# One product order for all gate/up blocks of a decoder step: A12's product before the second weight sum's

## The edit

All blocks use the order that only the first block of each FFN had. P2 (A12's product) moves from sixth to third place, ahead of P6 (the product of the second weight sum, S2); P6, G1 and V1 move back by one place. The count by which other engines wait for a step (`past`) follows the new order. Waits, operations and data stay as they were.

```diff
-STEPS = ("P1", "P5", "P6", "G1", "V1", "P2", "P7", "G2", "V2", "P4", "P3")
-STEPS0 = ("P1", "P5", "P2", "P6", "G1", "V1", "P7", "G2", "V2", "P4", "P3")
+STEPS = ("P1", "P5", "P2", "P6", "G1", "V1", "P7", "G2", "V2", "P4", "P3")
...
 def past(B, step):
-    return NSTEP * B + (STEPS if B % FT else STEPS0).index(step) + 1
+    return NSTEP * B + STEPS.index(step) + 1
...
-                for name in STEPS if b else STEPS0:
+                for name in STEPS:
```

## The program it belongs to

```python
D_MODEL = 1024; D_FF = 2816          # 22 tiles of 128 columns
def swiglu(h, wg, wu, wd):
    return (jax.nn.silu(h @ wg) * (h @ wu)) @ wd
...
        x = x + swiglu(rmsnorm(x, p["ffn_norm"][layer]), p["ffn_w_gate"][layer],
                       p["ffn_w_up"][layer], p["ffn_w_down"][layer])
```

## The kernel as it stood

| | before |
|---|---|
| time, median of 3 runs (lowest, highest) | 2431.46 us (2429.26, 2432.09) |
| profiled execution: its own time, its span | 2430.99 us, 2429.0 us |
| TensorE busy (matmuls) | 2353.9 us, 97% of the span |
| VectorE, ScalarE, GpSimd busy | 62%, 31%, 35% |
| chain that ended last: TensorE, VectorE | 80%, 12% |
| of it the three matmul lines of the block (L2370, L2373, L2374) | 12% each |
| granted TensorE clock, mean share of full speed | 0.992 |

### Profiler output for the unedited kernel

The page is one execution under the profiler, slowest core; times in us unless marked ns, Lnnn a source line. Parts: engine busy times, 40 slices in busy tenths (PEclk is TensorE's granted clock), DMA queues, the critical chain, the costliest instruction groups (busy, mean ns, idle before and its releaser), DMA issues.

```text
span 2429.0 us, 40635 instructions
## 1 busy us (share of the span) xinstructions
PE 2353.9 (97%) x16326; PEld 2278.1 (94%) x16326; DVE 1508.6 (62%) x2499; ACT 750.5 (31%) x1440; POOL 843.3 (35%) x557
## 2 busy tenths in 40 slices
PE   7889999999999999999999999999999999999998
PEld 6789999999999999999999766699999999999997
DVE  9993257555555577775524677766755555557766
ACT  4442134333333200031100367753433333320003
POOL 0003325544445443332332000043554444444431
PEclk9999999999999999999999999999999999999999
DMA  3155101221222422212255545210222222242212
GB/s 125 39 138 174 52 18 63 86 71 71 72 76 79 166 93 83 86 53 88 88 175 183 149 141 148 72 39 18 70 79 79 79 71 71 75 159 105 79 62 70
DMA packets 107540, 221.41 MB, mean 91 GB/s; under 512 B 35802, under 2 KB 59866, under 8 KB 107362
## 3 DMA queue, kind: packets, MB, share of 16 engines
q1 hardware_dynamic: 94130, 179.95, 23.2%
q10 hardware_dynamic: 13232, 38.94, 4.3%
HBM read 171.79 MB, written 44.71 MB: 89 GB/s over the span
## 4 chain that ended last, share of the span: by engine, by line
PE 80%; DVE 12%; issue 3%; DMA 2%; ACT 2%; POOL 1%; SPq 0%; DVEq 0%; ACTq 0%; POOLq 0%
PE pair L2116 42%; PE pair L2370 12%; PE pair L2373 12%; PE pair L2374 12%; DMA kpg<-cache_k 1%; PE pair L2605 1%; DVE nmx L1964 1%; DVE act_lo L1441 1%; DVE kpg L1360 1%; DMA zn<-zblk 1%; DVE Vp L1360 1%; DVE acc L1360 1%; DVE Vp L1782 1%; PE pair L2284 1%; DVE wmix L1994 0%
## 5 line engine op out<-in xcount | busy, mean ns | idle before, releaser
L2370 PE MATMUL pair<-act_hi,w_hi 128*128 128x344 f32 x1408 | 449.8, 319 | 3.5 <-DVE act_lo L1441 2.8
L2374 PE MATMUL pair<-act_hi,w_lo 128*128 128x344 f32 x1408 | 450.1, 320 | 0.0
L2373 PE MATMUL pair<-act_lo,w_hi 128*128 128x344 f32 x1408 | 449.9, 320 | 0.0
L2116 PE MATMUL pair<-act_hi,w_hi 128*128 128x344 f32 x1152 | 371.9, 323 | 4.9 <-DVE stage L1564 2.2
L2116 PE MATMUL pair<-act_hi,w_lo 128*128 128x344 f32 x1152 | 368.8, 320 | 0.0
L728 POOL CAST w_hi<-w_raw 128x1024 fp32r<-128x1024 f32 x90 | 115.3, 1282 | 729.6 <-issue 312.8
L2116 PE MATMUL pair<-act_lo,w_hi 128*128 128x344 f32 x1152 | 368.6, 320 | 0.0
L1360 DVE TENSOR_TENSOR X<-X,pair 128x344 f32<-128x344 f32 x528 | 253.2, 508 | 150.5 <-PE pair L2116 150.4
L2116 PE MATMUL pair<-hid_hi,w_hi 128*128 128x344 f32 x1056 | 338.2, 320 | 1.2 <-POOL w_lo L731 1.2
L2116 PE MATMUL pair<-hid_lo,w_hi 128*128 128x344 f32 x1056 | 338.4, 320 | 0.0
L2116 PE MATMUL pair<-hid_hi,w_lo 128*128 128x344 f32 x1056 | 338.0, 320 | 0.0
(11 more groups left out here) (308 smaller groups left out, 4203.7 us busy)
## 6 DMA issues: line engine op xcount, KB each, us to landing
w_raw<-w SPq DMA_DIRECT2D x180, 512.0 KB, 3.9
hid_raw<-hid SPq DMA_DIRECT2D x20, 1032.0 KB, 5.6
hid<-gate ACTq DMA_DIRECT2D x22, 516.0 KB, 2.7
hid<-gate_odd ACTq DMA_DIRECT2D x22, 516.0 KB, 2.6
kpg<-cache_k SPq DMA_DIRECT2D x16, 512.0 KB, 6.6
vpg<-cache_v SPq DMA_DIRECT2D x16, 512.0 KB, 6.3
qd<-qt SPq DMA_DIRECT2D x28, 256.0 KB, 5.1
ublk<-x_b SPq DMA_DIRECT2D x8, 576.0 KB, 7.7
```

What stands on the lines that cost most here:

```text
L2116: return t_.matmul(out, lhsT, rhs, start=start, stop=stop)
L2370: ins = t_.matmul(out, wh, rhs[k][0], start=first and k == 0, stop=False, skip_group_check=True)
L2373: t_.matmul(out, wh, rhs[k][1], start=False, stop=False, skip_group_check=True)
L2374: last = t_.matmul(out, wl, rhs[k][0], start=False, stop=k == HK - 1, skip_group_check=True)
```

## Measured

New time over old: 1.0049, so close to no change.

| | before | after |
|---|---|---|
| time, median of 5 runs (lowest, highest) | 2431.15 us (2427.0, 2432.09) | 2442.29 us (2440.64, 2445.49) |
| ratio after / before, 95% interval | | 1.0049 (1.0038 to 1.0059) |
| profiled execution: its own time, its span | 2430.99 us, 2429.0 us | 2440.64 us, 2438.8 us |
| TensorE busy (matmuls) | 2353.9 us, 97% | 2356.4 us, 97% |
| granted TensorE clock, mean share of full speed | 0.992 | 0.990 |

What follows compares the result with a forecast made beforehand. TensorE was taken to set the pace, with 132 matmuls per settled block running without a wait. Two FFNs at 5.5 - 1.5 = 4.0 us each add 8.0 us to 2431.46, giving 2439.5 us, range 2436.0 to 2442.0.

Steps and rivals of the forecast that it cites:

- Settled blocks: Settled blocks of each FFN: P1's copy ends at 563.19, P2 would start at 564.06, 0.9 us to spare, so no change.
- The later start of the hidden-row split: Last block: the hidden-row split starts later but has slack, so it should cost nothing.
- In the second block P2 waits 5.5 us for the copy: Second block of each FFN: TensorE waits from 396.10 to about 401.6 us for ScalarE's copy of P1, 5.5 us.
- The wait of 1.50 us behind VectorE's eviction goes: Second block of each FFN: P4's wait of 1.50 us behind VectorE's eviction of P7 should vanish.
- 4.0 us per FFN in sum: Second block of each FFN: 5.5 us of new wait less 1.5 us of vanished wait, net 4.0 us slower.
- The way to not slower: Second block: copy comes 5.5 us earlier, only two 1.50 us waits go, about 2428.5 us; chances within 0.2% 0.10, faster 0.04.

## Afterwards

### Why the prediction was right in its mechanism and short in its size

The main cause: in the second block of each FFN TensorE stands still for 5.33 us in front of P2, until ScalarE has copied P1's result out of the bank that P2 adds to, and then works on at half its clock for some 4 and 6 us. The wait, less one of 1.50 us that went, cost 3.83 us per FFN, and the low clock behind it 1.9 and 2.7 us. With the new order in the second block alone the kernel took 2443.95 us, like the full change (2442.29 us); with the old order in blocks 2 to 4 and the new one in all later ones it took 2429.98 us, like the kernel before (2430.64 us beside it).

- *Settled blocks, which follow the first few of an FFN, lose nothing.* Right, but for a trace: their copy still ends 0.9 us before P2 starts, and the 18 last blocks of each FFN in the new order cost 0.10 and 0.14 us together. The later start of the hidden-row split, which was to cost nothing, lies in these blocks.
- *In the second block P2 waits 5.5 us for the copy.* Right: TensorE idled 5.33 us, in both FFNs (5.49 us counted from P2's due start, as the forecast did). The copy is late there since ScalarE works through its program in order, and the SiLU ahead of it waits for VectorE, which is behind with the first block's results (the SiLU starts at 399.08 us, the copy at 399.99). With the copy taken ahead of that SiLU, into a buffer of its own, it ran at 392.13 us and the wait was gone. The Trainium skill says the same of the order in "PSUM — Partial Sum Buffer", section "Engine vs sequencer instructions": the ScalarE queue is strictly first in, first out. This trace agrees: ScalarE idled 5.38 us in front of the SiLU with the copy behind it. The order is not the whole cause: VectorE reads the first block's result in `tmp` until 396.36 us, so in that buffer the copy could not have run before; what the order alone costs was not tried.
- *The wait of 1.50 us behind VectorE's eviction goes.* Right: it is in neither FFN of after, and it comes back (1.49 us) as soon as P2 no longer waits.
- *4.0 us per FFN in sum.* This term was mis-sized, and it is the step that failed: I took a wait to cost only its length and put nothing for TensorE's pace behind it. The stretch from the first block's end to the down projection grew by 5.87 and 6.63 us, 2.04 and 2.80 us more than 5.33 - 1.50 = 3.83. TensorE came out of the wait at a granted clock of 0.50; counted by the starts of its matmuls the slow pace cost 1.9 and 2.7 us. With 32 matmuls put into the wait, whose results are overwritten, it kept 1.00, P2 started less than 0.1 us earlier, and the stretches shrank by 2.01 and 2.73 us, to 3.86 and 3.90 us over before. So of the 12.50 us lost in these stretches 7.66 are waits, some 4.6 the low clock that follows them, and the last 0.2 the settled blocks. That the idling lowered the clock, and not the weight transfers of the same moments, this run shows too: the transfers kept 0.78 of the DMA engines' time busy, at a clock of 1.00.
- *Predicted 2439.5 us, from 2436.0 to 2442.0.* The measured 2442.29 us lies just above. The 4.6 us of the low clock are larger than the 2.5 us that the range had left above its middle. That the total came so near the range is in part luck: the stretches grew by 12.5 us, the medians differ by 11.1 us, and in the profiled pair the rest of the kernel was 2.7 us shorter.
- *The way to not slower: ScalarE's backlog eases with the new order, and its copy comes 5.5 us earlier.* It did not: the copy came 10.65 us after P3's start in the first block (389.34 to 399.99), as before (390.36 to 401.03, 10.67 us). The backlog is the first block's, and its order was not changed.

The rows of before that the forecast went by did not warn of the clock: the waits in the blocks are 1.50 us at most, and the clock reads 1.00 behind them. But the trace of before did, early in the same execution. These are two stops of TensorE in front of 32 matmuls of one form, and a window behind each:

```profile
42.19 3.62 PE L2116 MATMUL pair<-ublk,RT 128*64 128x128 f32 x32 [4.13 <-DVE ublk L1360]
...
63.87 1.97 PE L2116 MATMUL pair<-ublk,RT 128*64 128x128 f32 x32 [1.81 <-DVE tw L1360]
...
43.20:44.20 1.00, 1.00 (x14) 1.00 (x12) 0.96 (x4) 0.00 (x0) 0.00 (x0) 0.50 0.06 16
...
64.00:66.00 2.00, 2.00 (x34) 1.83 (x34) 1.97 (x5) 1.99 (x2) 0.00 (x0) 1.00 0.04 8
```

Behind the wait of 4.13 us the clock reads 0.50, and the matmuls take 1.65 us longer than behind the wait of 1.81 us. The forecast wait of 5.5 us was longer than either, so a price of some such size belonged in the sum, or at least in the range. The Trainium skill states the behaviour in "TensorE: Matmul & The Clock Gate", section "Part 1: The HAM clock gate (the "warmup" mystery)": TensorE's clock has two levels, 1.2 and 2.4 GHz, and falls to the lower one when the engine has been idle. The trace agrees, with 0.50 behind the 5.33 us and 1.00 elsewhere in the block.

### What to carry to other kernels

An order that is free in the settled state has to be held against the first rounds as well, where the engines beside TensorE still work off what came before: take the start of the copy or eviction that the moved step waits for from each of the first blocks, not from a typical one. And a wait on TensorE's path of several microseconds is to be priced with the stretch behind it, by the granted clock in narrow windows: here 5.33 us of waiting cost some 7.2 and 8.0 us (5.33 + 1.9 and 5.33 + 2.7). The trace of before can hold such a price already, as here behind a wait of 4.13 us in another stage. When one such wait is removed, look for the next block in which the same step comes up too early.

### What the runs showed of the hardware

I had not expected that one wait of 5.33 us in a stretch that is otherwise full of matmuls lowers TensorE's clock: it went on at a granted clock of 0.50, while behind waits of 1.5 and 1.88 us it went on at 1.00. The length of the wait does not decide it alone. Early in the kernel, in a part that no run changed, TensorE stops in front of the same 32 matmuls for 2.95 us in the trace of before and for 2.94 us in that of the kernel with the filled wait:

```profile
72.91 3.62 PE L2116 MATMUL pair<-ublk,RT 128*64 128x128 f32 x32 [2.95 <-DVE tw L1360]
...
73.83 1.97 PE L2115 MATMUL pair<-ublk,RT 128*64 128x128 f32 x32 [2.94 <-DVE tw L1359]
```

In the first the clock behind it reads 0.54 (72.90 to 74.50), in the second 1.00 (73.80 to 75.80). Over the six traces the 32 matmuls behind this stop of 2.93 to 2.95 us took 1.97 to 3.62 us, and those behind the stop of 4.13 us, shown above, 2.68 to 3.68 us. And in before a wait of 2.15 us ends at 198.78 with the next matmuls at full pace, and only at 199.4, with TensorE busy again, the clock falls to 0.50.

Nor is the slow stretch of one length: behind the same wait it lasted some 4.3 us in the first FFN of the full change (400.57 to 404.8) and 6.0 us in the second (1736.89 to 1742.9), and some 5.0 and 5.9 us with the new order in the second block alone. What sets that length, and what decides whether the clock falls, was not tried.
